# A decoder step on eight cores: value tiles projected first, in token-major layout, and the steps placed anew

**Trace summary.** The page is one execution under the profiler, slowest core; times in us unless marked ns, Lnnn a source line. Parts: engine busy times, 40 slices in busy tenths (PEclk is TensorE's granted clock), DMA queues, the critical chain, the costliest instruction groups (busy, mean ns, idle before and its releaser), DMA issues.

```text
span 238.6 us, 4483 instructions; the slowest of 8 cores (236.8 to 238.6 us)
## 1 busy us (share of the span) xinstructions
PE 228.9 (96%) x1772; PEld 208.4 (87%) x1772; DVE 169.3 (71%) x330; ACT 126.7 (53%) x185; POOL 42.1 (18%) x29
## 2 busy tenths in 40 slices
PE   8989999999999999999999999998999999999990
PEld 8989979989899589999988798994898886899980
DVE  0359999993698889899984767994793733593424
ACT  2669927101555677533456697238976119955220
POOL 0000001055002340634504005001504400000000
PEclk9999999999999999999999999999999999999997
DMA  4888844823260347466340500710651680059702
GB/s 94 289 262 296 334 132 151 304 70 121 88 176 3 89 109 257 133 199 201 94 172 0 162 16 0 243 57 1 176 179 34 192 303 7 0 177 266 291 0 89
DMA packets 13000, 34.38 MB, mean 144 GB/s; under 512 B 2356, under 2 KB 5044, under 8 KB 12980
## 3 DMA queue, kind: packets, MB, share of 16 engines
q1 hardware_dynamic: 10532, 25.62, 32.8%
q0 software_dynamic: 2304, 8.39, 11.6%
q10 hardware_dynamic: 144, 0.10, 0.4%
HBM read 33.02 MB, written 1.08 MB: 143 GB/s over the span
## 4 chain that ended last, share of the span: by engine, by line
PE 86%; DMA 4%; ACT 3%; DVE 2%; SPq 1%; issue 1%; DVEq 0%; ACTq 0%
PE ps L1273 16%; PE ps L1274 15%; PE ps L1275 15%; PE ps L1352 9%; PE ps L1321 7%; PE ps L1300 6%; DMA x_all<-in_xT 4%; PE ps L1401 4%; PE ps L1454 3%; PE ps L1368 2%; PE ps L1488 2%; PE ps L1414 2%; ACT ti L738 1%; PE ps L1422 1%; PE ps L1281 1%
## 5 line engine op out<-in xcount | busy, mean ns | idle before, releaser
L1273 PE MATMUL ps<-xh,wh 128*128 128x342 f32 x216 | 71.0, 329 | 0.7 <-ACT ti L738 0.4
L1274 PE MATMUL ps<-xl,wh 128*128 128x342 f32 x216 | 69.0, 320 | 0.0
L1275 PE MATMUL ps<-xh,wl 128*128 128x342 f32 x216 | 68.9, 319 | 0.0
L1273 PEld LDWEIGHTS ps<-xh,wh 128*128 128x128 f32 x216 | 40.7, 188 | 5.9 <-issue 5.9
L1274 PEld LDWEIGHTS ps<-xl,wh 128*128 128x128 f32 x216 | 40.7, 188 | 0.0
L1275 PEld LDWEIGHTS ps<-xh,wl 128*128 128x128 f32 x216 | 40.7, 188 | 0.0
L569 POOL TENSOR_TENSOR wl<-wraw,wh 128x1024 fp32r<-128x1024 f32 x9 | 21.8, 2419 | 61.5 <-ACT wh L607 61.4
L1352 PEld LDWEIGHTS ps<-xo,wraw 128*128 128x128 f32 x192 | 22.7, 190 | 1.4 <-issue 1.3
L1352 PE MATMUL ps<-xo,wraw 128*128 128x130 f32 x192 | 23.8, 276 | 0.1
L583 POOL DMA_INDIRECT cbuf<-in_cache_a_k,index x8 | 10.4, 1300 | 51.4 <-DVE index L835 35.7
L607 ACT ACTIVATE wh<-wraw 128x1024 fp32r<-128x1024 f32 x9 | 9.5, 1060 | 18.5 <-DMA wraw<-in_w_in 18.4
(11 more groups left out here) (225 smaller groups left out, 402.3 us busy)
## 6 DMA issues: line engine op xcount, KB each, us to landing
wraw<-in_w_in SPq DMA_DIRECT2D x21, 512.0 KB, 6.0
x_all<-in_xT SPq DMA_DIRECT2D x8, 513.0 KB, 11.7
wo_raw<-in_w_out SPq DMA_DIRECT2D x8, 512.0 KB, 9.8
x_own<-in_x_own SPq DMA_DIRECT2D x1, 520.0 KB, 9.2
av<-in_c_restart SPq DMA_DIRECT2D x1, 513.0 KB, 5.6
wraw<-in_w_in SPq DMA_DIRECT2D x4, 128.0 KB, 7.3
wraw<-in_w_in SPq DMA_DIRECT2D x2, 256.0 KB, 11.0
wraw_first<-in_w_in SPq DMA_DIRECT2D x1, 512.0 KB, 16.3
```

Of the source, the lines that this page charges most:

```text
L1273: pe.matmul(out, wh[i][:, k, :], xh[:, k, cols], start=start, stop=False)
L1274: pe.matmul(out, wh[i][:, k, :], xl[:, k, cols], start=False, stop=False)
L1275: return pe.matmul(out, wl[i][:, k, :], xh[:, k, cols], start=False, stop=stop)
```

**Old kernel.**

| | before |
|---|---|
| time, median of 3 runs | 240.34 us (240.14 to 240.37) |
| the profiled execution: time, span of its slowest core | 240.58 us, 238.6 us |
| spans of the cores, mean granted clock | 236.8 to 238.6 us, 0.990 to 0.993 |
| busy PE, DVE, ACT, POOL | 228.9, 169.3, 126.7, 42.1 us |
| share of the chain that ended last: PE, DMA, ACT, DVE | 86%, 4%, 3%, 2% |
| HBM read | 33.02 MB |

**Task.**

```python
u = rms_norm(x, ln_pre) @ w_in                       # 1024 x 3072, fp32
qa, ka, va, ga, xb, gb, qc, kc, vc, gc = split(u)    # widths 256,256,256,256,512,512,256,256,256,256
a = diff_attn(qa, ka, va)                            # 4 heads, two softmaxes each, causal; sample: paged cache
b = rg_lru(causal_conv(xb))                          # width-4 conv, gates, linear recurrence over time
c = dilated_attn(qc, kc, vc)                         # (128,1), (512,4), (2048,16) windows
y = concat([rms_norm(a) * 0.8 * silu(ga), b * silu(gb), c * silu(gc)]) @ w_out
out = x + rms_norm(y, ln_post)
# also returned: k and v of a and c, the conv tail, the last recurrence state
```

**Change tried.** Value tiles: all four (va0, va1, vc0, vc1) are computed in the prologue, token-major: blocks of 128 x tokens are the stationary operand (for the first blocks every fourth or second token) and 512 value columns move, 8 blocks x 8 k x 3 products, in two halves of four blocks. x is loaded in halves of its columns. ACT copies the results out, scaled by rstd turned to token-major by eight transposes; the sample's values are summed by DVE and TensorE from the weights. The other 20 tiles follow in a new order (the last wide tile is xb3), and all small jobs have new places. The output's first seven k tiles are summed in one step (`yearly`), and the eighth (gb3's) is added after the last recurrence; the squares of the output are summed on TensorE instead of DVE.

```diff
-W_ORDER = ["ka0", "ka1", "qa0", "xb0", "qa1", "va0", "gb0", "kc0", "qc0", "xb1", "qc1", "kc1", "gb1", "xb2", "gb2",
-           "va1", "gb3", "xb3", "ga0", "vc0", "ga1", "vc1", "gc0", "gc1"]
+W_ORDER = ["xb0", "qa0", "ka0", "gb0", "ka1", "qa1", "xb1", "qc0", "kc0", "gb1", "kc1", "qc1", "xb2", "gb2", "xb3",
+           "gb3", "ga0", "ga1", "gc0", "gc1"]
+V_TILES = ["va0", "va1", "vc0", "vc1"]
+NW = len(W_ORDER)
...
+EARLY_MIX, LATE_MIX = [0, 1, 6, 7, 2, 3, 4], [5]
...
-WARM = 25
+WARM = 18
+HALF = [slice(0, 512), slice(512, TW)]
+TOKENS = [slice(b, 512, 4) for b in range(4)] + [slice(512 + b, 768, 2) for b in range(2)] + [slice(768, 896), slice(896, S)]
+V_PIECES = [(0, 1), (1, 2), (2, 4), (4, 6), (6, KT)]
...
 AFTER = {
...
+    ("xb0", 0): [("par", 0), ("gather", 0), ("gather", 1), ("gather", 2)],
+    ("gb0", 0): [("gatef", 2), ("lru1", 0), ("sA", 0)],
+    ("ka1", 0): [("gate", "gb0"), ("lru2", 0), ("sA", 1), ("expA", 0), ("kout", "ka0")],
+    ("ka1", 1): [("lru3", 0), ("expA", 1), ("prob", 0)],
+    ("ka1", 2): [("prob", 1), ("turn", 0)],
...
+    ("gb3", 0): [("gate", "gb3"), ("lru3", 2), ("svch", 4), ("gather", 15), ("woload", 0)],
+    ("ga0", 0): [("svch", 5), ("conv", 3), ("gate", "ga0")],
+    ("ga1", 0): [("svch", 6), ("gate", "ga1"), ("fR", 0), ("mix", 0), ("svch", 7), ("svC", 0)],
+    ("gc0", 0): [("gate", "gc0"), ("svsum", 0), ("gatef", 9)],
+    ("gc1", 0): [("gate", "gc1"), ("gatef", 10), ("sms", 0), ("gatef", 11), ("pv", 3), ("smix", 0), ("smix", 1), ("mix", 1), ("lru1", 3),
+                 ("lru2", 3), ("lru3", 3), ("xback", 0), ("yearly", 0)],
 }
 for _t, _n in enumerate(W_ORDER):
...
-    if 5 <= _t < NT - 2:
+    if 1 <= _t < NW - 2:
         STEPS.append(("wload", _t + 2))
...
             def load_w(t):
                 if W_USE[t]:
-                    job_complete(sync, last_job(t - (RING_W if t > 2 * RING_W else RING_W + 1)))
+                    job_complete(sync, last_job(t - RING_W))
+                else:
+                    sync.wait_ge(v_step, 2 * t + 2)
+                    sync.wait_ge(vsamp_done, 2 * t + 2)
...
                 if kind == "woload":
-                    job_complete(sync, ("big", BIG[-1], 2))
+                    job_complete(sync, ("big", WIDE[-1], 2))
                     for n in range(KT):
                         sync.dma_start(wo_raw[n][:], a["w_out"][n]).then_inc(wo_in[n], 16)
...
+            for h in range(2):
+                blocks = range(4 * h, 4 * h + 4)
+                for k in range(KT):
+                    pe.wait_ge(wvh_done, piece_of(k) + 1)
+                    pe.wait_ge(xh_done[h], k + 1)
+                    for p in range(3):
...
+                        for b in blocks:
+                            out = bank(("v", b)).rearrange("p (t n) -> p t n", n=P)
+                            ins = pe.matmul(out, (xh, xl, xh)[p][:, k, TOKENS[b]], of_k((wh, wh, wl)[p], k),
+                                            start=(k == 0 and p == 0), stop=(k == KT - 1 and p == 2))
...
+                    if h and k == STAT_AT:
...
+                        for c in range(3):
+                            slot_free(pe, ("stat", c))
+                            statistics(c)
+            for i in range(2):
...
+                for b in range(4):
+                    ins = pe.transpose(bank(j)[:, b * P:(b + 1) * P], rstd[:, TOKENS[4 * i + b]], ident[:])
...
+                if kind == "yearly":
...
+                    pe.wait_ge(lru_mix, 3)
+                    for n in range(KT):
+                        pe.wait_ge(wo_in[n], 16)
+                        output(n, EARLY_MIX)
                 if kind == "y":
-                    output(arg, range(AHEAD_OF if arg < AHEAD else 0, 3)).then_inc(job_done, 1)
+                    if arg == 0:
+                        pe.wait_ge(lru_mix, 4)
+                        slot_free(pe, ("ystat", 0))
+                    output(arg, LATE_MIX).then_inc(job_done, 1)
+                    if arg >= 3:
+                        output_square(arg - 3)
```

More of the change, by code:

```diff
@@ L76 @@
-W_USE = [W_SLOT[:t].count(W_SLOT[t]) for t in range(NT)]
-WARM = 25
-AFTER = {
[L82 to L120, removed]
-}
@@ L122 @@
-SPLIT_LATER = [W_NO[n] for n in BIG if W_NO[n] >= 4]
-SPLIT_AT = {n: ([u for u in SPLIT_LATER if u == W_NO[n] + 1], [u for u in SPLIT_LATER if u == W_NO[n] + 2]) for n in BIG}
+K_ORDER = ["ka0", "ka1", "kc0", "kc1"]
+FULL_ORDER = [n for n in WIDE if n[0] == "x"]
+RING_W, RING_F, RING_C = 3, 2, 3
+W_SLOT = [t % RING_W for t in range(NW)]
+W_USE = [t // RING_W for t in range(NW)]
+WARM = 18
+HALF = [slice(0, 512), slice(512, TW)]
+TOKENS = [slice(b, 512, 4) for b in range(4)] + [slice(512 + b, 768, 2) for b in range(2)] + [slice(768, 896), slice(896, S)]
@@ L270, in build @@
         yc, ti = at("yc", [P, TW]), at("ti", [P, TW])
+        y_end = top[0]
         top[0] = y_base
-        sq = {k: at(f"sq{k}", [P, TW]) for k in (0, 1)}
+        sqsum = at("sqsum", [P, TW])
+        sq = [[at(f"sq{h}0", [P, HALF[h].stop - HALF[h].start]) for h in range(2)]]
+        assert top[0] <= y_end
+        top[0] = y_end
         r_base = top[0]
@@ L296, in build @@
         top_c = top[0]
-        top[0] = v_base
-        sq[2] = at("sq2", [P, TW])
-        assert top[0] <= v_end
         top[0] = k_base
-        sq[6] = at("sq6", [P, TW])
+        sq += [[at(f"sq{h}{i}", [P, HALF[h].stop - HALF[h].start]) for h in range(2)] for i in (1, 2)]
         assert top[0] <= k_end
@@ L317, in build @@
         g_end = top[0]
[L318 to L322, removed]
         gth = at("gth", [P, 2, OW])
-        x_own, xo = at("x_own", [P, KT, OW]), at("xo", [P, KT, OW])
+        xo = at("xo", [P, KT, OW])
         qf = at("qf", [P, 4, OW])
@@ L362, in sums, with outputs, of_k, of_piece @@
         def sums(c):
-            n = STAT_COLS[c].stop - STAT_COLS[c].start
-            j = ("stat", c)
-            return ps[:, BANK[j], CW:CW + n] if c == 2 else bank(j, n)
+            return bank(("stat", c), STAT_COLS[c].stop - STAT_COLS[c].start)
+        def outputs(n):
+            return ps[:, BANK["y", n], n % 2 * W_BR:n % 2 * W_BR + OW]
+        def of_k(tiles, k):
+            return tiles[k // 2][:].rearrange("p (t k) n -> p t k n", k=2)[:, :, k % 2, :]
+        def of_piece(tiles, i):
+            lo, hi = V_PIECES[i]
+            return of_k(tiles, lo) if hi - lo == 1 else tiles[lo // 2][:]
         def banks(job):
@@ L379, in build @@
         page_in = sem("page_in")
-        x_in = [sem(f"x_in{k}") for k in range(KT)]
-        w_in = [sem(f"w_in{i}") for i in range(RING_W + 1)]
-        w_piece = [[sem(f"w_piece{t}0"), sem(f"w_piece{t}1"), w_in[t]] for t in range(2)]
+        x_in = [[sem(f"x_in{k}{h}") for h in range(2)] for k in range(KT)]
+        w_in = [sem(f"w_in{i}") for i in range(RING_W)]
+        wv_in = [sem(f"wv_in{i}") for i in range(len(V_PIECES))]
+        g_pre_in = sem("g_pre_in")
         wo_in = [sem(f"wo_in{i}") for i in range(KT)]
@@ L507, in _ @@
             sync.dma_start(o["conv_s"], a["state_conv"][1:3, :]).then_inc(misc_out, 16)
-            job_complete(sync, ("stat", 2))
+            for t in range(RING_W):
+                load_w(t)
+            job_complete(sync, ("v", NQ - 1))
             sync.wait_ge(xo_done, 1)
@@ L585, in gather @@
                                         element_offset=c * CH * W_BR).then_inc(c_in[i % RING_C], 16)
+            for k in range(1, KT):
+                pool.wait_ge(squared[1], k + 1)
+                if k > 1:
+                    pool.wait_ge(added[1], k - 1)
+                pool.tensor_tensor(sqsum[:, HALF[1]], sqsum[:, HALF[1]], sq[k % 3][1][:], ALU.add).then_inc(added[1], 1)
+            split_w(0)
             for kind, arg in STEPS:
@@ L621, in _ @@
-            act.dma_start(small[:], a["small"]).then_inc(small_in, 16)
-            act.preload_act_table_set(ROOTS)
-            split_piece(0, 0)
-            act.wait_ge(small_in, 16)
-            high(0)
-            split_piece(1, 0)
-            high(1)
-            square(0)
-            split_piece(0, 1)
-            split_piece(1, 1)
-            for k in range(2, KT):
-                if k == 4:
-                    split_piece(0, 2)
-                    split_piece(1, 2)
-                high(k)
-                for i in SQUARES[k]:
-                    square(i)
@@ L639, in _, with square, high @@
-            split_w(3)
+            def square(k, h):
+                act.wait_ge(x_in[k][h], 16)
+                if k > 3:
+                    act.wait_ge(added[h], k - 3)
+                out = sq[k % 3][h][:] if k else sqsum[:, HALF[h]]
+                act.activation(out, x_all[:, k, HALF[h]], ACT.Square).then_inc(squared[h], 1)
+            def high(k, h):
+                act.wait_ge(x_in[k][h], 16)
+                act.activation(xh[:, k, HALF[h]], x_all[:, k, HALF[h]], ACT.Copy, scale=small[:, G_PRE + k:G_PRE + k + 1])\
+                    .then_inc(xh_done[h], 1)
@@ new lines, in split_piece @@
+            def split_piece(i):
```

(159 more changed lines are left out.)

272 lines of the change are left out of this document (117 added, 155 removed), and 5 rows, old and new, of the table AFTER.

**Forecast.** TensorE, busy 50.00 of 50 us in mid-kernel at full clock, was taken to bound the kernel. Sum: 240.3 - 4 (work) + 9 (gc0 stall) + 1.5 (mid-kernel waits) + 0.5 (clock), about 247; predicted 246.5 us, range 239.5 to 252.

**Effect.** The edit cost 22.4% of the run time.

| | before | changed |
|---|---|---|
| time, median | 240.32 us (240.14 to 240.37) | 294.79 us (292.04 to 296.46) |
| ratio | | 1.2235, 95% interval 1.2182 to 1.2288: 53.7 us more |
| profiled execution: span of its slowest core | 238.6 us | 291.5 us |
| mean granted clock of the cores | 0.990 to 0.993 | 0.905 to 0.928 |
| busy PE, DVE, ACT, POOL | 228.9, 169.3, 126.7, 42.1 us | 243.5, 180.2, 131.4, 48.5 us |

What follows compares the result with a forecast made beforehand.

Steps and rivals of the forecast that it cites:

- 4 us less: Whole kernel: net saving of TensorE work and waits, from dropped transposes, earlier start and fewer odd waits, less added products.
- the shorter start as 1 us: Prologue: a smaller first load may start the products 1 us sooner.
- its savings in transposes and odd waits: TensorE: four value transposes dropped, 3.7 us; fewer odd waits, another 1 or 2 us.
- The two value layouts cost the same: Value tiles: 98,500 columns before, 98,300 now, both about 46 us on TensorE, so no gain.
- Output weights ahead of gc0's: After xb3: eight output-weight loads queue ahead of gc0's, which lands some 19 to 21 us after xb3.
- a stall of 8 to 10 us: Before gc0: TensorE has about 10 us of work after xb3, then stalls 8 to 10 us; 9 in the sum.
- For 1 or 2 us of waits: Mid-kernel: later attention with the same DVE and ACT work costs 1 or 2 us; 1.5 in the sum.
- the 28 of the forecast: Mid-kernel: attention starts some 28 us later than before.
- another 1: Idle end: the granted clock, 0.73 there, may cost another 1 us; 0.5 in the sum.
- only TensorE's side, 1.2 us: Prologue: transposing rstd and summing the sample's values adds an estimated 1.2 us.

Runs made afterwards that it cites:

- repaired version: The changed kernel with output-weight loads behind those of gc0 and gc1, and VectorE's reciprocals of rstd ahead of half of the sample's value products: 281.48 us, ratio 1.1717.

**Why the prediction was wrong.**

The forecast was 246.5 us (239.5 to 252), slower by 6; the time was 294.8 against 240.3 us, slower by some 54. The direction held; the size was off by a factor of nine, for two terms that the forecast held to be small, the waits in mid-kernel and the clock, and for waits that it did not have, at the start and for gathers.

**The main cause.** TensorE, which had been idle 9.7 us in 238.6, is idle 48.0 in 291.5, and behind its long idle stretches it runs at 1.2 instead of 2.4 GHz (granted clock 0.50), which costs another 17.4 us (its busy time in windows of 1 us, times one minus the granted clock, summed). Its work fell by 2.8 us. The new order makes it wait in four stretches: at the start for x (4.3 us up to 20 us), after the value products for rstd, the reciprocal root of the mean squares (5.6 us), from 100 to 225 us for the attention and recurrence steps of the other engines (15.6 us, before 1.0), and from 225 to 250 us for gathered values and for the weights of the gate tile gc0 (12.0 us). Each of the last three was changed by an experiment. The clock's part was shown by itself: filling the waits with 72 useless matmuls made a repaired version 8.3 us faster (273.0 us). Of the some 54 us, two moves in the order of loads and of VectorE's work gave back 12.4. In that repaired version the rest is again waits and their clock, 36.2 us idle and 16.7 us of clock; no run removed all of them.

**The work: about right as a number, in part by luck.** "4 us less" came out as 2.8, but 2.7 of these are seven warm-up products fewer (8.40 us before, 5.68 now). The forecast had the shorter start as 1 us, and its savings in transposes and odd waits, net of the added products, as 3. Without the warm-up TensorE's work at full clock is the same in both kernels, 220.5 and 220.4 us. The two value layouts cost the same, 0.160 us for 342 and 0.237 for 512 columns, as the forecast had from the count of columns.

**Output weights ahead of gc0's: the mechanism right, its price about right.** The forecast had the eight output-weight loads ahead of gc0's in one queue, gc0's landing 19 to 21 us after the last wide tile (xb3), and a stall of 8 to 10 us; its own terms, 19 to 21 less 10, give 9 to 11. The load was issued 4.9 us after the end of xb3 and took 19.2 us; TensorE reached gc0 24.1 us after xb3, and waited 7.2 us for this load alone. Moving the output-weight loads behind gc0's and gc1's brought 9.6 us. The Trainium skill, "DMA: Bandwidth & Descriptors", section "Queues, rings and completion order", says that each DMA engine takes a ring's descriptors in order; the landing, 19.2 us with 4.2 MB ahead and 4.3 us at the median of the whole kernel, agrees. What the forecast left out: TensorE waits another 5.4 us just before, for gathers of cached values, which come by another queue and land late too. With the output weights moved, the longer of these waits stayed, 4.64 us for 4.69.

**"For 1 or 2 us of waits" in mid-kernel: this step failed.** It put the whole middle at 1.5 us because VectorE's and ScalarE's work did not grow. The waits are 15.6 us, against 1.0 before. The first scores came at 101.3 us against 50.8 before, 50 us later and not the 28 of the forecast. For the first long wait there, what counted was the order of work on the other engines. From the second score product to the first turn (the transposes of the attention weights) it took 7.0 us before and takes 13.4 now, while TensorE's own steps between fill about 9. The new list puts the first recurrence on VectorE between the two: its steps run from 112.6 to 118.6 us, while the exponentials that the attention step needs had ended at 113.46 us. Had the distance stayed at 7.0 us, those 9 us of steps would have covered it; this is an estimate from these rows, as no run moved the recurrence. For the waits further on, the load on VectorE is a small part at most: with 19.6 us of its work left out, all of it behind the first turn, the time was 281.0 against 281.5 us. Placement is a part: with the first turns put a chunk later, and six other steps moved, the wait before the first turn went and 3.2 us came back, but two later waits grew by 4.3 us. Before, the attention steps also had value tiles around them, work of TensorE that needs nothing of attention. That their going first is a reason for the later waits is argued from the two orders; no run put the value tiles back.

**The clock at "another 1" us: this step failed hardest for its size.** The forecast took the clock of 0.73 over the idle end as a small thing at the edge, and its sum has 0.5 us for it. The same fall comes behind the long waits in the midst of the work: from 252 to 256 us TensorE is busy all the time at 0.50, and a gate tile takes 3.83 us there, not 1.9. The measured cost is 17.4 us. The Trainium skill, "TensorE: Matmul & The Clock Gate", section "HAM oscillation — how this bites in real kernels", describes a kernel that is made slow again and again by the waits between its products; this case agrees, with 17.4 us.

**Waits not seen at the start.** The forecast had the prologue gain a microsecond by its smaller first load. The products did start 2.4 us sooner (7.3 against 9.7), but then waited 1.97 and 1.82 us for the next x pieces. And VectorE made 16 products for the sample's values first, most of them 0.75 us long and done at 58.9 us, and then three reciprocals of 2.23 us, so that rstd was complete at 66.1 us, where the value products had ended at 60.7. The forecast counted only TensorE's side, 1.2 us. Moving the reciprocals ahead brought 2.2 us by itself, within the spread of the runs, since the remaining products then held up TensorE in turn.

**What to carry to other kernels.**

When one engine is at 100% in a profile, the other engines' chains are hidden behind it, and the profile doesn't show how much room they have. A chain also has no fixed length: it grows with whatever the new order puts ahead of its steps on each engine (here from 7.0 to 13.4 us between the same two TensorE steps). Before changing the order, go along each such chain from the first producer to the last consumer, add what stands ahead of it in the new lists, and check that as much independent work of the bound engine lies between. By that argument, which no run tested directly, work that depends on nothing, such as the value tiles here, is worth most late, as filling. Count a TensorE wait of several microseconds with the half clock behind it: here 38 us of new idle time brought 17 us of clock.

**What the runs showed of the hardware.**

- The clock follows TensorE's being busy, be it with useless work: with 72 products of ones, put into its waits, the granted clock was 1.00 from 228 to 244 us, where it had been 0.71, and 0.98 to 0.99 over the whole span instead of 0.92 to 0.95.
- A VectorE instruction on two values took 2.12 us instead of 0.17. It began at 116.38 us and ended at 118.50; POOL's subtraction of a weight tile ran from 114.57 to 118.48:

```profile
116.38 2.12 DVE L1040 TENSOR_SCALAR hl<-yc 128x2 f32<-128x2 f32 x1
```

```profile
114.57 3.91 POOL L575 TENSOR_TENSOR wl<-wraw,wh 128x1024 fp32r<-128x1024 f32 x1 [18.46 <-ACT wh L620]
```

  It lies in the chain to the first turn, so about 2 of the 4.54 us of that wait may be this collision; it was not tried by itself. The Trainium skill, "SBUF — State Buffer", section "SBUF: two separate sides", tells of a port pair that VectorE and GpSimd hold in turn for a whole instruction; the two ends, 0.02 us apart, agree with that.
- Gathers on one queue land late beside loads on another: one that TensorE waited for landed 11.4 us after its issue (5.3 us at the median of the kernel's gathers), with 288 to 366 GB/s in all from 236 to 248 us. The output weights alone are not it: with their loads put behind those of the last gate tiles, a gather issued at 229.50 us, 4.6 us before the first of them, still took 11.4 us. No run took the loads away.
